# A limit on open weight transfers that closes from ten to three, in place of three throughout

## The diff under test

SyncE's wait ahead of unit u is no longer for the landing of unit u - 3, but for that of unit u - in_flight(u). The limit is ten for units 0 to 66, where the ring's own wait already holds the issue back to ten, and then falls by one per eight units: nine for units 67 to 74, eight for 75 to 82, and so on, four for 107 to 114 and three for 115 to 122. Nothing else is changed: the ring, the order of the units, and all other engines' programs are the same.

```diff
 RING = 10
-IN_FLIGHT = 3
+IN_FLIGHT, TAPER = 3, 8
...
+def in_flight(u):
+
+    return min(RING, IN_FLIGHT + (U_END - 1 - u) // TAPER)
+
...
                 if u >= RING:
                     sp.wait_ge(unit_done, u - RING + 1)
-                if u > IN_FLIGHT:
-                    unit_loaded(sp, u - IN_FLIGHT, 1)
+                if u > in_flight(u):
+                    unit_loaded(sp, u - in_flight(u), 1)
                 if u < U_END - 1 - HALVED:
                     sp.dma_start(w_st[:, u % RING, :], w_stream[u, :, 0:UNIT]).then_inc(w_loaded[u % RING], 16)
```

## The computation

```python
h = rms_norm(x, pre_norm_g[i])
proj = jnp.einsum('bsd,dn->bsn', h, w_in[i])
(q_a, k_a, v_a, z_a, f_a, q_b, k_b, v_b, z_b, g_a, g_b) = jnp.split(proj, cuts, axis=-1)
...
y_a = forgetting_attention(q_a, k_a, v_a, log_f)          # 8 heads of 128
y_a = jnp.einsum('bsc,cd->bsd', y_a * jax.nn.silu(z_a), w_o_fox[i])
...
y_b = sliding_window_sink_attention(qr, kr, v_b, sinks[i])  # 16 heads of 64, 2 of keys
y_b = jnp.einsum('bsc,cd->bsd', y_b * jax.nn.silu(z_b), w_o_swa[i])
merged = jax.nn.sigmoid(g_a) * y_a + jax.nn.sigmoid(g_b) * y_b
out = jnp.einsum('bsd,de->bse', merged, w_out[i])
x = x + rms_norm(out, post_norm_g[i])
e = jnp.einsum('bsp,pd->bsd', p[i].astype(x.dtype), w_ple[i])
gate = jax.nn.sigmoid(jnp.einsum('bsd,de->bse', x, w_ple_gate[i]))
x = x + gate * e
```

## Baseline

| | |
|---|---|
| time, three executions | 412.39, 413.15, 424.08 us; median 413.15 us |
| the profiled execution | 410.0 us, span of its slowest core 407.7 us |
| spans of the eight cores | 405.4 to 407.7 us |
| TensorE busy (matmul) | 345.6 us, 85% of the span |
| VectorE, ScalarE, GpSimd busy | 98.9, 94.5, 27.4 us |
| DMA | 132.09 MB a core, mean 324 GB/s, 97.5% of 16 engines' span on the main queue |
| chain of work that ended last | TensorE 50%, DMA 45% |

### One profiled run, no edit

One profiled execution on the slowest core, in us unless ns is written; L12 is line 12 of the kernel. 1 busy time (PEld: TensorE's weight loads), 2 busy tenths in 40 slices (PEclk: granted clock), 3 DMA queues, 4 the chain that ended last, 5 costly groups with the idle time before them and its releaser, 6 DMA issues.

```text
span 407.6 us, 5383 instructions; the slowest of 8 cores (405.4 to 407.7 us)
## 1 busy us (share of the span) xinstructions
PE 345.6 (85%) x2172; PEld 199.8 (49%) x2172; DVE 98.9 (24%) x229; ACT 94.5 (23%) x198; POOL 27.4 (7%) x36
## 2 busy tenths in 40 slices
PE   0498999999999999999999979899766766676875
PEld 0186577493655584746685564583221221231454
DVE  5545314704242603220602020500000110000401
ACT  5714252605142514121413021510100000100111
POOL 4792000000000000000000000000000000000000
PEclk9999999999999999999999989999999999999999
DMA  8999999999999999999999999999999999999994
GB/s 217 315 335 337 334 337 326 330 339 312 342 329 324 334 326 334 331 334 329 331 334 329 323 334 321 326 335 339 337 335 329 339 328 339 334 337 335 344 312 157
DMA packets 19751, 132.09 MB, mean 324 GB/s; under 512 B 2192, under 2 KB 2832, under 8 KB 4496
## 3 DMA queue, kind: packets, MB, share of 16 engines
q1 hardware_dynamic: 19728, 131.76, 97.5%
HBM read 131.49 MB, written 0.26 MB: 323 GB/s over the span
## 4 chain that ended last, share of the span: by engine, by line
PE 50%; DMA 45%; DVE 2%; SPq 1%; ACT 1%; issue 1%; DVEq 0%; ACTq 0%
DMA w_st<-w_stream 45%; PE acc L873 21%; PE acc L879 8%; PE acc L880 7%; PE acc L881 7%; PE sc L987 1%; PE tp L1065 1%; PE tp L1100 1%; PE tp L965 1%; PE sc L997 1%; PE yv L1024 1%; DVE w_lo L629 1%; PE yv L1014 1%; ACT w_hi L482 0%; DVE causal L634 0%
## 5 line engine op out<-in xcount | busy, mean ns | idle before, releaser
L873 PE MATMUL acc<-w_st,h_own 128*64 128x512 f32 x512 | 120.5, 607 | 2.4 <-DMA w_st<-w_stream 2.4
L873 PEld LDWEIGHTS acc<-w_st,h_own 128*64 128x64 f32 x512 | 33.8, 137 | 61.9 <-issue 59.2
L629 DVE TENSOR_TENSOR w_lo<-w_st,w_hi 128x512 fp32r<-128x512 f32 x72 | 46.2, 703 | 45.1 <-ACT w_hi L482 45.1
L879 PE MATMUL acc<-hT,w_hi 128*128 128x256 f32 x160 | 47.5, 297 | 5.4 <-DVE w_lo L629 5.4
L482 ACT ACTIVATE w_hi<-w_st 128x512 fp32r<-128x512 f32 x72 | 39.4, 619 | 37.0 <-DMA w_st<-w_stream 30.6
L880 PE MATMUL acc<-hT,w_hi 128*128 128x256 f32 x160 | 46.2, 289 | 0.0
L881 PE MATMUL acc<-hT,w_lo 128*128 128x256 f32 x160 | 46.1, 288 | 0.0
L873 PE MATMUL acc<-w_st,gates 128*64 128x512 f32 x128 | 31.1, 601 | 17.3 <-DMA w_st<-w_stream 17.3
L873 PE MATMUL acc<-w_st,yT 128*64 128x512 f32 x128 | 30.7, 600 | 12.4 <-DMA w_st<-w_stream 12.4
L879 PE MATMUL acc<-w_hi,hT 128*128 128x256 f32 x128 | 36.5, 285 | 1.6 <-DVE w_lo L629 1.6
L879 PEld LDWEIGHTS acc<-hT,w_hi 128*128 128x128 f32 x160 | 31.6, 198 | 10.2 <-issue 10.2
(11 more groups left out here) (146 smaller groups left out, 232.9 us busy)
## 6 DMA issues: line engine op xcount, KB each, us to landing
w_st<-w_stream SPq DMA_DIRECT2D x119, 1024.0 KB, 9.4
w_st<-w_stream SPq DMA_DIRECT2D x7, 512.0 KB, 8.9
xr<-x_rest SPq DMA_DIRECT2D x2, 768.0 KB, 8.5
own_sb<-x_own SPq DMA_DIRECT2D x1, 538.5 KB, 4.2
w_st<-w_stream SPq DMA_DIRECT2D x2, 256.0 KB, 7.9
small_sb<-small SPq DMA_DIRECT2D x1, 256.0 KB, 10.1
out_y<-gated SPq DMA_DIRECT2D x1, 128.0 KB, 5.6
out_y<-gated SPq DMA_DIRECT2D x2, 64.0 KB, 1.6
```

The source lines that it names most:

```text
L629: dve.tensor_tensor(w_lo[:, u % RING, piece(i)], w_st[:, u % RING, piece(i)], w_hi[:, h % PARTS, piece(i)].bitcast(F32), ALU.subtract).the ...
L873: r_ = pe.matmul(out_[b * OWN:(b + 1) * OWN, :], lhs, w_st[:, u % RING, at_ + b * n:at_ + (b + 1) * n], start=first, stop=last)
L879: pe.matmul(out_, lhs[0], rhs[0], start=start, stop=False)
```

## Measured

New time over old: 0.9957, so close to no change.

The changed kernel takes 410.19 us (median of 20 executions, 409.44 to 412.94) against 412.45 us for the kernel before (median of 20) on the same chip. The ratio is 0.9957, 95% interval [0.9938, 0.9976]: a gain of 1.8 us, small but clear of its uncertainty there. A median here counts every execution of a kernel, also its few slow ones (three of the 20 of the kernel before took 423.78 us and more), while a ratio leaves these out, so the two can differ by some tenths of a per cent. The forecast was 412 us, 406 to 420.

The account below looks back on a forecast made before the run. The weight stream was taken to bound the kernel: 131.8 MB at about 333 GB/s, 396 us, plus a few microseconds of start and some 6 us of tail. Sum: 413 - 1 = 412 us, range 406 to 420.

Parts of the forecast that it names:

- the share of 0.99 to 1.00: From 60 to 360 us the 16 DMA engines don't lack work, at 331 to 334 GB/s, so further transfers only queue.
- 131.8 MB at 333 GB/s, 396 us: Weight stream on the path to the end, 396 us, beside a few microseconds of start and some 6 us of tail.
- estimate of 28 us from issue to landing: With nine units in flight, each takes 9 x 3.13 = 28 us to land, at the same rate.
- That SyncE's wait for landings could be taken away for nothing: SyncE's 311.0 us of waits at line 333: earlier issue gives TensorE its data no sooner, as the DMA engines have work.
- the forecast's list of waits: SyncE's waits: 311.0 us for landings at line 333, only 1.0 + 0.2 us at line 394 for a free slot.
- That three is enough: Three units in flight keep the engines supplied, 3.13 us a unit; 1% of 60 us may be gained here and there.
- so the tail stays: Behind the last landing at 401.8 us, some 6 us stay, since the last eight units have the old limit of three.
- engines that run dry at three: Single engines running dry at a window of three: 1 to 2 us to gain in all, 1 us in the sum.
- The forecast's slower case: Engines or cores drift apart with ten units open; three extra units at the end, 9.4 us, 422.5 us; chance 0.14.

Follow-up runs that it names:

- the second measurement: The changed kernel, unaltered, timed again against the kernel before on a chip where the latter takes 412.51 us: 410.81 us, ratio 0.9964.
- the first measurement: The changed kernel timed against the kernel before, which takes 412.45 us on the same chip: 410.19 us, ratio 0.9957.

## Review

### Why the prediction was right

**The main cause: with three open units of 1 MB the 16 DMA engines already have nearly all the work they can take, so more open units mostly wait longer.** On one chip the kernel took 447.41 us with two open units throughout, 405.32 us with three and 406.50 us with ten. With the change a unit is 20.6 us on its way instead of 9.4 us, and the engines' share of busy time from 60 to 360 us goes from 0.996 to 0.998, the rate from 333.4 to 335.2 GB/s (means of eight cores). The forecast read this off the share of 0.99 to 1.00 and off 131.8 MB at 333 GB/s, 396 us of a 408 us span, and that carried: 412 us forecast, 410.19 us measured. (The forecast started from 413.15 us, the median of three executions; 20 gave 412.45 us, so 0.7 us of the difference was there before the change.) Its estimate of 28 us from issue to landing with nine open was too high for the median, 20.6 us, because a ring slot also stays taken by a unit that has landed and is not used yet: SyncE now waits 191.8 us for TensorE to free one. On a chip where the kernel before takes 403.61 us the change gave 404.00 us, no difference (ratio 1.0012, interval 0.9997 to 1.0028).

**That SyncE's wait for landings could be taken away for nothing.** SyncE waited 311.0 us for landings before, the longest entry of its queue, and another 26.0 us at line 394, which the forecast's list of waits left out; this changes none of its sums. With the change it waits 191.8 us for TensorE to free a ring slot, and 137.1 us for landings. A wait of the issuing queue says how the queue is paced, not that the stream wants for work; that is read from the DMA engines, their share and their rate. The Trainium skill gives an HBM limit of about 358 GB/s for a core in "DMA: Bandwidth & Descriptors", Specifications; the 332 to 339 GB/s that these traces show from 60 to 360 us with three or more open units lie 5 to 7% under it. No limit on open units that was tried had more than 339.4 GB/s there.

**That three is enough was near its edge, and the forecast didn't see how near.** With two open units throughout, the kernel took 447.41 us, 10.2% more than before: 303.4 GB/s at a share of 0.950. When SyncE issues with a limit of two, one unit is still open, 3.13 us of work at the full rate; with three it is two units, 6.3 us. The reading, which no trace shows directly, is that some engine has used up 3.13 us of work before the slowest has landed its part of the unit before and the next issue has arrived, but hardly any uses up 6.3 us. By the Trainium skill ("DMA: Bandwidth & Descriptors", Why a DMA increments its semaphore by 16 and not by 1) the engines of one transfer finish independently, and only the full count says that all has landed. The trace doesn't tell the 16 engines apart, so their unevenness is inferred, but from marks that move with the limit:

- Where the limit closes, the share falls. In the change it closes from four to three at about 370 us, and from 365 to 385 us the rate is 309.0 instead of 336.2 GB/s, the share 0.966 instead of 0.994.
- With ten for the first 67 units and three from there on, the dip stood at 215 to 225 us instead: shares of 0.964 and 0.962 on two chips, against 0.994 with three throughout on the first of the two and 0.999 in the kernel before, and none near 370 us (0.991 on both).
- With ten to the end there was no dip near 370 us (0.996 and 0.992 from 365 to 385 us), but the stream ended raggedly: the mean share from 390 to 395 us was 0.755 against 0.891 with three open on the same chip, while the last landing came 1.5 us later (396.9 against 395.4 us, means of the cores).

Engines without work are only part of the loss. From three open units to two on one chip the share fell by 4.8% (0.998 to 0.950) but the rate by 10.2% (337.8 to 303.4 GB/s), and where the change closes its limit the share fell by 2.8% and the rate by 8.1%. So the engines that were counted busy also moved less in their busy time. Why is open, and the share alone shows too little of such a loss.

At an issue under a limit of three two units remain open, so an engine that is dry there must, by this reading, be over two units, some 6 us, ahead of the slowest. That would be the drift that a loose limit permits. The forecast said that the last eight units keep the old limit "so the tail stays", and left this out. It was wrong in that term: at the close the stream lost about 8% for 20 us, (336.2 - 309.0) / 336.2 x 20 = 1.6 us. It had gained (335.2 - 333.4) / 333.4 x 300 = 1.6 us from 60 to 360 us, so in those two traces they cancel, and the mean spans of their eight cores are both 406.7 us.

**The size of the gain.** The forecast put 1 us for engines that run dry at three, with 1 to 2 us as the bound; 1.8 us was measured. That the size fits is in part luck, since it depends on the chip: on two measurements where the kernel before takes 412.5 us the ratio was 0.9957 and 0.9964; where it takes 403.61 us, 1.0012. How much of the gain on the slower chip is a faster mean core and how much is cores that lie closer together is not settled: over the second measurement the mean core's span fell by 1.1 us and the slowest core's by 1.5 us as averages, by 0.7 and 1.8 us as medians. Closer cores alone are not enough for it, since the kernel with three open for the first 67 units and the change's own limits afterwards had as small a distance from the mean core to the slowest (2.0 us taken execution by execution, as with the change; 2.4 us before) and was not faster: 411.62 us, ratio 0.9996 (interval 0.997 to 1.0022, against 0.994 to 0.9987 for the whole change there). So the gain seems to come from the first 67 units. On that chip the traces have 329.4 GB/s from 60 to 205 us with three open and 334.9 GB/s with ten, at shares of 0.996 and 0.995; the former is of the longest execution of its kernel, 415.43 us, and between the two traces of the first measurement the step was only from 333.1 to 335.0 GB/s. Where the kernel before takes 405.77 us it was from 337.0 to 337.6 GB/s. Why three open units give that chip less was not settled, and whether ten in the first 67 units alone brings the whole gain there was not tried.

**The slower outcome that didn't come.** The forecast's slower case was that engines which drift apart while ten units are open delay the end by three units, 9.4 us. The dip and the ragged end are what such a drift would leave, but ten open units to the very end cost only 0.23% and 0.21% on two chips, about 0.9 us. The taper is worth about half of that, if anything: 404.00 us with it and 404.47 us without, on one chip, with intervals that overlap.

### What to carry to other kernels

Before a limit on open transfers is loosened, look at the busy share of the DMA engines in the stretch that bounds the kernel: at 0.99 more open transfers did little but lengthen the way from issue to landing. Look at the rate beside it, since a share of 0.95 here went with a rate 10% down. A limit is worth checking from below as well, since one too few cost 10% here and seven too many cost 0.2%. A gain of half a per cent on one chip should be measured on a second before it is believed.

### What the runs showed of the hardware

- Between two and three open 1 MB transfers on a core lie 42 us of 406 us; between three and ten at most 2 us either way.
- Closing a limit has a small price of its own. By the rates it was 0.2 and 0.4 us where ten went to three at once (332.4 against 339.2 GB/s and 325.0 against 338.0 GB/s for 10 us, at shares of 0.962 and 0.964), and 0.7 to 1.6 us over 20 us at the last of single steps (322.5 against 334.4, 319.6 and 309.0 against 336.2 GB/s, at shares of 0.980, 0.976 and 0.966).
- The same kernel takes 403.6, 405.8 and 412.5 us on different chips, 2.2% apart, at bulk rates of 333 to 339 GB/s with three units open. On one with 412.5 us cores 5 to 7 had median spans of 408.0 to 408.6 us over 21 executions and the others 407.0 to 407.7 us; with the change all eight had 406.3 to 406.8 us.
